# Base-block inverses swept on GpSimd in two passes of two chunks, and branch products over four PSUM banks

## What was changed

For blocks 0 to 2 the base sweep is made in two passes, one for chunks 0 and 1, one for chunks 2 and 3, each on 32 partitions. The first pair is gathered after the second chunk of the joined stage and swept behind that stage's square roots; the second pair is swept at the top of GpSimd's next turn of the loop. Each pair has its own transposition, stores, loads and TensorE wait. Block 3 is gathered in two pairs and swept on VectorE as one. The branch products go through banks 0, 1, MERGE and CHAIN in turn.

```diff
+    def branch_bank(i, half):
+        return half_bank((0, 1, MERGE, CHAIN)[i % 4], half)
...
-    def sweep_bases(eng, b, first, count):
+    def sweep_columns(eng, rows, first, count):
 
+        k = rows.stop - rows.start
         for c in range(first, min(first + count, BASE - 1)):
...
-            step = tmp_c[:, 0:n * w].rearrange("p (r c) -> p r c", c=w)
+            step = tmp_c[rows, 0:n * w].rearrange("p (r c) -> p r c", c=w)
             eng.drain()
-            eng.tensor_tensor(step, nt_c[:, c, c + 1:BASE].unsqueeze(2).to_broadcast([NBASE * NC, n, w]),
-                              inv_c[:, c:c + 1, 0:w].to_broadcast([NBASE * NC, n, w]), ALU.mult)
+            eng.tensor_tensor(step, nt_c[rows, c, c + 1:BASE].unsqueeze(2).to_broadcast([k, n, w]),
+                              inv_c[rows, c:c + 1, 0:w].to_broadcast([k, n, w]), ALU.mult)
             eng.drain()
-            last = eng.tensor_tensor(inv_c[:, c + 1:BASE, 0:w], inv_c[:, c + 1:BASE, 0:w], step, ALU.add)
+            last = eng.tensor_tensor(inv_c[rows, c + 1:BASE, 0:w], inv_c[rows, c + 1:BASE, 0:w], step, ALU.add)
...
             for b in range(NB):
                 n = KVT * b
                 if b:
-                    gather(b - 1)
+                    gather(b - 1, 1)
                 for u in range(KVT - RING):
                     load_for(n + u + RING)
+                    if b and u == 3:
+                        store_inverses(b - 1, 0)
+                    if b and u == 4:
+                        load_inverses(b - 1, 0)
...
                 load_for(n + KVT + 2)
+                if b:
+                    store_inverses(b - 1, 1)
+                    load_inverses(b - 1, 1)
                 for k in range(2, 2 * SLABS):
                     load_slab(2 * SLABS * b + k)
+                    if k == 5:
+                        gather(b, 0)
...
             for b in range(NB):
                 if b:
-                    sweep_bases(pool, b - 1, 0, BASE - 1)
+                    pool.wait_ge(begun, 2 * b)
+                    pool.wait_ge(gathered, 16 * 2 * b)
+                    sweep_columns(pool, rows_of_pair(1), FIRST_COLUMNS, BASE).then_inc(inverted, 1)
+                    pool.drain()
                 if b < NB - 1:
                     norm_power(b + 1)
                 for t in range(NT):
                     key_root(NT * b + t)
+                if b < NB - 1:
+                    pool.wait_ge(begun, 2 * b + 1)
+                    pool.wait_ge(gathered, 16 * (2 * b + 1))
+                    sweep_columns(pool, rows_of_pair(0), 0, BASE).then_inc(inverted, 1)
+                    pool.drain()
...
             def stage_a(b):
                 if b:
-                    begin_inverse(b - 1)
+                    begin_inverse(b - 1, 1)
...
-                    if b and u == KVT - 1:
-                        end_inverse(b - 1)
+                    if b and u == 5:
+                        end_inverse(b - 1, rows_of_pair(0), 2 * b - 1)
+                    if b < NB - 1 and u == KVT - 1:
+                        begin_inverse(b, 0)
...
                     if t < NT - 1:
                         keep_x(c + t + 1)
+                    if t == 0 and b < NB - 2:
+                        end_inverse(b, rows_of_pair(1), 2 * b + 2)
                     decays_and_values(b + 1, t)
...
                 if b == NB - 1:
 
+                    end_inverse(b - 1, rows_of_pair(1), 2 * b)
                     for i in range(5):
                         high(G_ATQ + i + 2)
...
                 b, t = divmod(c, NT)
-                if t == 0:
-                    pe.wait_ge(imaged, 16 * 2 * NBASE * (b + 1))
+                if t % 2 == 0:
+                    pe.wait_ge(imaged, 16 * 2 * NBASE * (2 * b + t // 2 + 1))
...
-                elif i >= 2:
-                    pe.wait_ge(br_used, i - 1)
-                by_feature(g, half_bank(i % 2, 0), lambda k: oA_hi[:, k, :], lambda k: oA_lo[:, k, :], range(4))
+                elif i >= 4:
+                    pe.wait_ge(br_used, i - 3)
+                by_feature(g, branch_bank(i, 0), lambda k: oA_hi[:, k, :], lambda k: oA_lo[:, k, :], range(4))
```

More of the change, by code:

```diff
@@ L299, in layer_program @@
     assert top[0] <= usable, (top[0], usable)
-    blocks_nt, blocks_t, blocks_u = [nc.dram_tensor(f"scratch_{n}", (NB, NBASE, NC, BASE, BASE), fp32, kind="Internal").ap()
+    blocks_nt, blocks_t, blocks_u = [nc.dram_tensor(f"scratch_{n}", (NB, 2, NBASE, NC // 2, BASE, BASE), fp32, kind="Internal").ap()
                                      for n in ("nt", "t", "u")]
@@ L438, in own_chunk, with base_rows, rows_of_pair @@
         return b == NB - 1 and t >= NT - OT
-    def base_rows(img, n):
-        return all_heads(img)[n * BASE:(n + 1) * BASE, :, n * BASE:(n + 1) * BASE]
+    def base_rows(img, n, pair):
+        chunks = slice(NC // 2 * pair, NC // 2 * (pair + 1))
+        return all_heads(img)[n * BASE:(n + 1) * BASE, chunks, n * BASE:(n + 1) * BASE]
+    PAIR_ROWS = NBASE * NC // 2
+    def rows_of_pair(pair):
+        return slice(PAIR_ROWS * pair, PAIR_ROWS * (pair + 1))
+    BOTH = slice(0, 2 * PAIR_ROWS)
     def own_half(ap):
         return ap[:, :, BLK - OWN:BLK]
-    def sweep_bases(eng, b, first, count):
+    FIRST_COLUMNS = 0
+    def sweep_columns(eng, rows, first, count):
+        k = rows.stop - rows.start
         for c in range(first, min(first + count, BASE - 1)):
-            if c == 0:
-                eng.wait_ge(begun, b + 1)
-                eng.wait_ge(gathered, 16 * (b + 1))
             n, w = BASE - 1 - c, c + 1
-            step = tmp_c[:, 0:n * w].rearrange("p (r c) -> p r c", c=w)
+            step = tmp_c[rows, 0:n * w].rearrange("p (r c) -> p r c", c=w)
             eng.drain()
-            eng.tensor_tensor(step, nt_c[:, c, c + 1:BASE].unsqueeze(2).to_broadcast([NBASE * NC, n, w]),
-                              inv_c[:, c:c + 1, 0:w].to_broadcast([NBASE * NC, n, w]), ALU.mult)
+            eng.tensor_tensor(step, nt_c[rows, c, c + 1:BASE].unsqueeze(2).to_broadcast([k, n, w]),
+                              inv_c[rows, c:c + 1, 0:w].to_broadcast([k, n, w]), ALU.mult)
             eng.drain()
-            last = eng.tensor_tensor(inv_c[:, c + 1:BASE, 0:w], inv_c[:, c + 1:BASE, 0:w], step, ALU.add)
-            if c == BASE - 2:
-                last.then_inc(inverted, 1)
+            last = eng.tensor_tensor(inv_c[rows, c + 1:BASE, 0:w], inv_c[rows, c + 1:BASE, 0:w], step, ALU.add)
+        return last
     with nc.Block() as block:
@@ L533, in _, with flat_blocks, gather, store_inverses @@
             load_slab(1)
[L534 to L539, removed]
-                for n in range(NBASE):
[L541 to L553, removed]
+            def flat_blocks(blocks):
+                return blocks.rearrange("n q r c -> (n q) r c")
+            def gather(b, pair):
+                done = 2 * b + pair
+                sp.wait_ge(f_ready, NT * b + 2 * (pair + 1))
+                for n in range(NBASE):
+                    sp.dma_start(blocks_nt[b, pair, n].rearrange("q r c -> r q c"), base_rows(ck_nt, n, pair)).then_inc(parked, 16)
+                sp.wait_ge(parked, 16 * NBASE * (done + 1))
+                sp.dma_start(nt_c[rows_of_pair(pair), :, :], flat_blocks(blocks_nt[b, pair])).then_inc(gathered, 16)
+            def store_inverses(b, pair):
+                done, rows = 2 * b + pair, rows_of_pair(pair)
+                sp.wait_ge(inverted, done + 1)
+                sp.dma_start(flat_blocks(blocks_t[b, pair]), inv_c[rows, :, :]).then_inc(img_stored, 16)
+                sp.wait_ge(transposed, done + 1)
+                sp.dma_start(flat_blocks(blocks_u[b, pair]), nt_c[rows, :, :]).then_inc(img_stored, 16)
+            def load_inverses(b, pair):
+                done = 2 * b + pair
+                sp.wait_ge(img_stored, 32 * (2 * NB if b == NB - 1 else done + 1))
+                if done:
+                    sp.wait_ge(imaged, 16 * 2 * NBASE * done)
                 if b:
@@ L559, in load_inverses @@
                     for n in range(NBASE):
-                        sp.dma_start(base_rows(img, n), blocks[b, n].rearrange("q r c -> r q c")).then_inc(imaged, 16)
+                        sp.dma_start(base_rows(img, n, pair), blocks[b, pair, n].rearrange("q r c -> r q c")).then_inc(imaged, 16)
             for b in range(NB):
@@ L575, in _ @@
                         load_unit(g)
-                if b:
-                    store_inverses(b - 1)
-                    load_inverses(b - 1)
                 if b == NB - 1:
@@ L594, in _ @@
                 load_for(n + KVT + 2)
+                if b:
+                    store_inverses(b - 1, 1)
+                    load_inverses(b - 1, 1)
                 for k in range(2, 2 * SLABS):
                     load_slab(2 * SLABS * b + k)
+                    if k == 5:
+                        gather(b, 0)
             for g in range(G_ATQ + RING, len(STREAM)):
                 if g == G_ATQ + RING + 1:
```

(57 more changed lines are left out.)

## The program it belongs to

```python
def gated_delta_rule(q, k, v, g, beta):
    ...
    L = jnp.where(strict, jnp.einsum('bnhid,bnhjd->bnhij', kb, k) * decay, 0.0)
    eye = jnp.eye(C, dtype=F32)
    T = lax.linalg.triangular_solve(L + eye, jnp.broadcast_to(eye, L.shape), left_side=True,
                                    lower=True, unit_diagonal=True)
    u = jnp.einsum('bnhij,bnhjd->bnhid', T, v * beta[..., None])
    w = jnp.einsum('bnhij,bnhjd->bnhid', T, kb * jnp.exp(gc)[..., None])
    ...
    _, o = lax.scan(step, state0, xs)
    return o.transpose(1, 0, 3, 2, 4).reshape(B, S, H, dv)

# in token_mixers
    y_attn = o_attn.astype(h.dtype) @ w_branch[:ATTN_Q_WIDTH]
    y_dn = o_dn.astype(h.dtype) @ w_branch[ATTN_Q_WIDTH:]
    merged = jax.nn.sigmoid(gate_a) * y_attn + jax.nn.sigmoid(gate_d) * y_dn
    return merged @ w_out
```

## Where the time went without the edit

| what | value |
|---|---|
| time, median of 3 runs | 1009.86 us |
| the profiled execution's own time | 1010.43 us |
| span of the profile (slowest core) | 1008.7 us |
| PE busy | 795.2 us, 79% |
| DVE busy | 525.8 us, 52% |
| ACT busy | 422.9 us, 42% |
| POOL busy | 199.2 us, 20% |
| chain that ended last | PE 48%, DVE 14%, issue 10%, ACT 9%, DMA 9%, POOLq 4% |

### Profiler output for the unedited kernel

How to read it: one execution, slowest core, us unless ns; L and a number is a source line. 1 busy time by engine, 2 the same in 40 slices (tenths; PEclk the granted TensorE clock), 3 DMA queues, 4 the chain that set the end, 5 groups by cost and what they waited for, 6 DMA issues and landing times.

```text
span 1008.7 us, 15208 instructions; the slowest of 8 cores (989.0 to 1008.7 us)
## 1 busy us (share of the span) xinstructions
PE 795.2 (79%) x5651; PEld 686.4 (68%) x5651; DVE 525.8 (52%) x1128; ACT 422.9 (42%) x960; POOL 199.2 (20%) x255
## 2 busy tenths in 40 slices
PE   1239948981989949799497975589987899999997
PEld 0117825771766737577396764479877799999997
DVE  2055754373573655646535568712256565555554
ACT  2145647243452445523344533443333354444442
POOL 1000001581105811068000124234410000000000
PEclk9569976996798979989697977878998989999999
DMA  8808773535533446325540322142344435555553
GB/s 248 279 1 275 246 250 95 178 125 128 207 92 122 184 115 234 90 84 188 129 143 27 131 75 63 52 116 83 90 133 135 146 111 183 188 183 176 185 190 104
DMA packets 65003, 145.88 MB, mean 145 GB/s; under 512 B 31264, under 2 KB 32416, under 8 KB 62880
## 3 DMA queue, kind: packets, MB, share of 16 engines
q1 hardware_dynamic: 64352, 144.86, 45.1%
q10 hardware_dynamic: 576, 0.04, 0.0%
HBM read 132.29 MB, written 12.58 MB: 144 GB/s over the span
## 4 chain that ended last, share of the span: by engine, by line
PE 48%; DVE 14%; issue 10%; ACT 9%; DMA 9%; POOLq 4%; SPq 3%; DVEq 2%; POOL 1%; ACTq 0%
PE ps L1780 22%; PE ps L2216 6%; PE ps L1901 6%; DMA w_raw<-in_wstream 3%; POOLq L455 2%; DVE acc L1301 2%; POOLq L458 2%; DVE tmp_c L456 2%; DVE xs L1209 2%; DVE inv_c L459 1%; DMA img_u<-scratch_u 1%; DMA kept_lo<-w_lo 1%; PE ps L2032 1%; PE ps L1892 1%; PE ps L1749 1%
## 5 line engine op out<-in xcount | busy, mean ns | idle before, releaser
L1780 PE MATMUL ps<-h_hi,w_hi 128*128 128x256 f32 (+2 forms) x800 | 267.5, 334 | 23.5 <-DVE w_lo L1170 14.2
L1780 PE MATMUL ps<-h_lo,w_hi 128*128 128x256 f32 (+2 forms) x800 | 261.9, 327 | 0.0
L1780 PE MATMUL ps<-h_hi,w_lo 128*128 128x256 f32 (+2 forms) x800 | 261.3, 327 | 0.0
L1780 PEld LDWEIGHTS ps<-h_hi,w_hi 128*128 128x128 f32 x800 | 160.2, 200 | 40.0 <-DVE w_lo L1170 14.3
L722 ACT ACTIVATE w_hi<-w_raw 128x1024 fp32r<-128x1024 f32 x120 | 126.5, 1055 | 109.7 <-PE ps L1780 47.4
L1170 DVE TENSOR_TENSOR w_lo<-w_raw,w_hi 128x1024 fp32r<-128x1024 f32 x100 | 122.3, 1224 | 89.8 <-ACT w_hi L722 89.7
L1780 PEld LDWEIGHTS ps<-h_hi,w_lo 128*128 128x128 f32 x800 | 159.9, 200 | 10.9
L1780 PEld LDWEIGHTS ps<-h_lo,w_hi 128*128 128x128 f32 x800 | 160.4, 201 | 10.0
L1301 DVE SCALAR_TENSOR_TENSOR acc<-cin,taps,acc 128x512 f32<-128x512 f32 (+1 forms) x108 | 83.5, 773 | 8.0 <-ACT acc L791 2.5
L456 POOL TENSOR_TENSOR tmp_c<-nt_c,inv_c 64x31 f32<-64x31 f32 (+15 forms) x93 | 56.1, 604 | 49.8 <-ACT inv_c L830 24.0
L786 ACT ACTIVATE cin<-ps 128x512 f32<-128x512 f32 x32 | 19.1, 597 | 109.7 <-PE ps L1780 50.0
(11 more groups left out here) (307 smaller groups left out, 1484.4 us busy)
## 6 DMA issues: line engine op xcount, KB each, us to landing
w_raw<-in_wstream SPq DMA_DIRECT2D x120, 512.0 KB, 4.4
ada_slab<-in_ada_w SPq DMA_DIRECT2D x32, 512.0 KB, 5.2
w_hi<-kept_hi SPq DMA_DIRECT2D x24, 512.0 KB, 4.8
w_lo<-kept_lo SPq DMA_DIRECT2D x24, 512.0 KB, 5.7
xs<-in_x SPq DMA_DIRECT2D x8, 1024.0 KB, 12.6
ada_buf<-in_ada_w SPq DMA_DIRECT2D x8, 1024.0 KB, 23.3
xt<-in_x_tok SPq DMA_DIRECT2D x12, 512.0 KB, 5.5
kept_hi<-w_hi SPq DMA_DIRECT2D x8, 512.0 KB, 3.2
```

The lines of the kernel that those rows point to most:

```text
L1780: last = pe.matmul(dst, w, (lo if part == 1 else hi)(k), start=(first and k == kk[0] and part == 0), stop=(final and k == kk[-1] and part ...
```

## Forecast, written ahead of the run

GpSimd was to become the bound: 44 us more work against 38 us idle, 6 to 9 us per block, three times, about 23 us; the banks win back 2. Forecast 1031 us, range 1008 to 1050.

## Timing with the edit

Change in run time: +4.4%.

The changed kernel takes 1053.39 us, the median of 4 runs (1052.41 to 1056.69), against 1009.96 us beside it: a ratio of 1.0438, 95% interval 1.0414 to 1.0461, so it is slower by 43.4 us. In the last two experiments one die of the chip ran at a lower clock in every execution, of the kernel before too, so there the cores of the other die are compared.

What follows compares the result with a forecast made beforehand.

Steps and rivals of the forecast that it cites:

- A pass on 32 partitions costs what the sweep on 64 costs: GpSimd's base sweep: halving the partitions saves no time, so a second pass of 41 to 47 us comes per block.
- GpSimd becomes the bound, 6 to 9 us per block: Between blocks: GpSimd's 44 us more work against 38 us of idle time adds some 6 to 9 us per block.
- Three times: The cost of 6 to 9 us per block comes three times, block 3 included: about 23 us.
- The slabs may add a little: The slabs queued behind the second pair's images may add a little time; no size given.
- The old wait goes: Ends of stage A: the first pass starts some 12 us earlier, so TensorE's 44.2 us of waits for images go.
- Four banks win 2 us: Branch products over four banks win back 2 of TensorE's 3.2 us of waits there.

Runs made afterwards that it cites:

- the last two experiments: Changed kernel with image transfers behind the loads: second pass cut to one column, 979.0 us; both passes whole, 1021.5 us; kernel before, 997.8 us.

## Afterwards

### Why the prediction was wrong in size, though right in direction

It forecast 1031 us (1008 to 1050) and 1053.39 came: slower, as said, but by 43.4 us and not 21. GpSimd's square roots, four to a block, mark the stages in what follows: from the last root of one block to the first of the next is the way to that block, from the first to the last root is its joined stage. By these marks the ways to blocks 1 and 2 grew by 15.9 us together (12 to 18 forecast), the way to block 3 by 19.6 (6 to 9 forecast), and the joined stages of blocks 1 and 2 by 8.2 (nothing forecast but "a little" for the slabs).

**A pass on 32 partitions costs what the sweep on 64 costs: right.** The instruction of 256 elements took 0.61 us on 64 partitions before and 0.61 us on 32 after, and a pass 43.7 and 46.8 us where 41 to 47 were forecast. The Trainium skill, GPSIMD Engine Reference, section Instruction dispatch, says that each of GpSimd's cores works on its own 16 partitions of an instruction that all receive; by that, 32 partitions in place of 64 leave two more cores without work and shorten nothing, and the trace agrees (0.61 us at either width). The rate that led the prediction there, 2.4 ns per element at 64 and at 128 partitions, proved less: it compared two different operations, and it is no constant, as the same instruction took 0.23 us for 31 elements, 7.4 ns each.

**GpSimd becomes the bound, 6 to 9 us per block: right for blocks 1 and 2.** The ways to these blocks rose by 9.2 us (84.2 to 93.4) and 6.7 us (86.1 to 92.8). GpSimd had waited for VectorE's sums before it made the norm's reciprocal roots (`n_rs`), which TensorE needs there; now it waited only 0.16 us, on issue. One reading was off by little: the 38 us counted as idle up to the next square root hold `n_rs` itself (1.01 us at 380.36), so about 37 were idle:

```profile
380.36 1.01 POOL L650 TENSOR_TENSOR n_rs<-n_ss,minus_half 128x4 f32<-128x4 f32 x1 [23.09 <-DVE n_ss L1202]
```

This second pass is the main cause of the measured outcome: with it cut to its last column, all else as changed, the kernel took 1.0109 of the kernel before instead of 1.0438, so about 33 of the 43 us hang on that pass. By the marks it is 38.4 us, 15.5 of them on the way to block 3 (147.1 to 131.6), where mostly the queue that waited for the pass held TensorE, as told next.

**"Three times": this is the step that failed.** The term for block 3 was set at 6 to 9 us by the same rule, GpSimd's extra work less its idle time. It was 19.6 us (127.5 to 147.1), and not by that rule: with both passes whole, but the image transfers behind the weight loads and ScalarE's transposition of the second pair behind the query units, the way to block 3 took 125.7 us, 1.8 less than before the change. In that order the second pass still cost 4.6 us there (121.1 with the pass cut to its last column). The rest of the cost was the order. SyncE's one queue stopped at the first pair's store until ScalarE's transposition, then issued eight image loads, and only then the weights that ScalarE was waiting for. It did the same again with the second pair: it stood 25.3 us until the pass had ended, and the next weights were issued 8.7 us after that and took 7.1 us to land. The prediction had seen ScalarE's transposition ahead of the weights there and not the loads of the weights themselves. ScalarE did wait for the pass at that place, 9.8 us; moving this transposition and the second pair's transfers together, behind the query units, gave back 5.5 us, and no run moved one without the other.

**"The slabs may add a little": too small, and not the slabs.** The joined stages of blocks 1 and 2 grew by 4.4 and 3.8 us, nearly all between the first and the second root (11.9 to 16.0 and 12.1 to 16.5 us). TensorE is busy there throughout, before and after, but its granted clock fell from 0.98 on average to 0.70 and 0.68. On the profiled core eight of the same matmuls took 1.16 us before, at 1.00 (2.4 GHz), and 2.08 after, at 0.50 (1.2 GHz). Before, TensorE had been busy without a wait from 379.68 us on, and its clock rose ahead of the stretch; after, it had just waited 4.9 us for `n_rs`, and the clock rose only about 11 us into its work. That the second pass brings this is shown: with the image transfers behind the loads and the pass whole, the stretch took 16.5 us at 0.68; with the pass cut to its last column in the same order, 11.9 and 12.2 us at 0.99 and 0.97. That the wait for `n_rs` is the link between pass and clock is read from the trace. With the pass cut the joined stages were still 1.7 to 4.1 us longer than before the change, but behind the second root, where the trace shows the chain running through the second pair's transposition and images. The prediction had put TensorE's clock at nothing. On the way to block 3, too, 6.7 of the 19.6 us are the same matmuls at a lower granted clock (0.82, before 0.87), and 12.9 are idle time.

**The old wait goes: right.** With GpSimd as the bound nothing of it could show in the time. Of the 44.2 us of waits for images the split could win 19.8 us in these runs, and that with the second pass cut to its last column and the image transfers behind the loads, where the kernel took 979.0 us beside 997.8 us.

**Four banks win 2 us: wrong.** Alone on the kernel before they gave 1.0004 (0.9983 to 1.0024), which leaves room for 1.7 us at most. In the changed kernel's trace the wait for the bank is gone, and 2.9 us of waits for the low parts of the weights stand there, from the same VectorE.

### What to carry to other kernels

Splitting GpSimd's sweep by partitions doubled it (47.2 us on 64 partitions, 43.7 and 46.8 on 32 each). What made an instruction shorter was fewer elements per partition (0.61 us for 256, 0.23 for 31), so a split along the free dimension, or of the steps, is the one to try; no run here tried it. When an engine gets more work in a cycle, count its idle time up to what it must deliver next, and list what stands behind the new work in its queue. When TensorE will wait in a new place, reckon with a lower granted clock behind the wait (here about 8 us in two joined stages). When a transfer that waits for a computation is moved ahead in a DMA-issuing queue, list the loads behind it and who needs them: here the order of the transfers, with one transposition, cost 20.9 us, more than the 19.8 that the split could win.

### What the runs showed of the hardware that was not expected

How much a sweep instruction on GpSimd costs hangs on what VectorE does. The prediction had reckoned with that (41 to 47 us for a pass), but not with a price on VectorE's side. The timeline of both engines in the changed kernel, around the end of one pass and the start of the next:

```profile
352.70 0.23 POOL L467 TENSOR_TENSOR tmp_c<-nt_c,inv_c 32x31 f32<-32x31 f32 x1
...
353.37 2.40 DVE L1341 SCALAR_TENSOR_TENSOR acc<-cin,taps,acc 128x512 f32<-128x512 f32 x3
353.63 0.58 POOL L467 TENSOR_TENSOR tmp_c<-nt_c,inv_c 32x31 f32<-32x31 f32 x1 [0.30 <-issue]
354.35 0.72 POOL L470 TENSOR_TENSOR inv_c<-inv_c,tmp_c 32x31 f32<-32x31 f32 x1
```

The same instruction takes 0.23 us beside small VectorE work and 0.58 us while VectorE runs the taps of the convolution (L1341, two inputs from SBUF). The price is paid on both sides: that VectorE group went from 773 to 827 ns each (83.5 to 89.3 us busy) as GpSimd swept twice as long, and was back at 766 with the second pass cut to one column. The Trainium skill, GPSIMD Engine Reference, section Specifications, names this sharing of the SBUF interface with VectorE instructions of two SBUF inputs, and the trace agrees (0.23 against 0.58 us).

The issue of one of the small image loads takes SyncE about 0.45 us, so the eight of them hold its queue for 3.7 us before the next load is issued.
